# Exchanging rotary feature halves by transfers within SBUF instead of a TensorE product, in the second of two transformer blocks

**Profile.** The page is one execution under the profiler, slowest core; times in us unless marked ns, Lnnn a source line. Parts: engine busy times, 40 slices in busy tenths (PEclk is TensorE's granted clock), DMA queues, the critical chain, the costliest instruction groups (busy, mean ns, idle before and its releaser), DMA issues.

```text
span 1900.8 us, 26439 instructions
## 1 busy us (share of the span) xinstructions
PE 1890.4 (99%) x10040; PEld 1604.6 (84%) x10040; DVE 1308.5 (69%) x2228; ACT 1111.5 (58%) x1738; POOL 10.2 (1%) x24
## 2 busy tenths in 40 slices
PE   9999999999999999999999999999999999999998
PEld 7888899888888888888988888888988888988887
DVE  6555877586755575558776766556868888868887
ACT  6444766555644564456764555445757666657664
POOL 0000000000000000000000000000000000000000
PEclk9999999999999999999999999999999999999999
DMA  8555435545655455545455546554535555435552
GB/s 295 199 188 183 161 136 193 175 163 178 217 189 188 166 191 190 190 160 177 156 178 172 172 154 228 199 184 153 172 117 188 189 188 203 171 115 192 192 189 100
DMA packets 93005, 339.84 MB, mean 179 GB/s; under 512 B 10368, under 2 KB 10640, under 8 KB 92496
## 3 DMA queue, kind: packets, MB, share of 16 engines
q1 hardware_dynamic: 91152, 329.49, 50.4%
q0 software_dynamic: 1584, 8.58, 1.3%
q10 hardware_dynamic: 144, 0.09, 0.0%
HBM read 337.05 MB, written 1.06 MB: 178 GB/s over the span
## 4 chain that ended last, share of the span: by engine, by line
PE 96%; DVE 3%; DMA 1%; ACT 0%; issue 0%; DVEq 0%; SPq 0%; ACTq 0%
PE stream L1960 14%; PE stream L1962 13%; PE stream L1961 13%; PE acc L1960 9%; PE acc L1962 9%; PE acc L1961 9%; PE stream L2441 7%; PE stream L2442 4%; PE stream L1954 3%; PE stream L1955 3%; PE stream L1956 3%; PE stream L2052 1%; PE acc L2164 1%; DVE w_lo L1114 1%; PE stream L1980 1%; PE acc L2441 0%
## 5 line engine op out<-in xcount | busy, mean ns | idle before, releaser
L1114 DVE TENSOR_TENSOR w_lo<-w_raw,w_hi 128x1024 fp32r<-128x1024 f32 x623 | 758.3, 1223 | 381.4 <-ACT w_hi L585 379.6
L585 ACT ACTIVATE w_hi<-w_raw 128x1024 fp32r<-128x1024 f32 x623 | 654.9, 1055 | 393.7 <-PE stream L1962 275.5
L1960 PE MATMUL stream<-w_hi,h_both 128*128 128x512 f32 x1024 | 404.9, 395 | 0.0
L1962 PE MATMUL stream<-w_lo,h_both 128*128 128x512 f32 x1024 | 399.1, 390 | 0.0
L1961 PE MATMUL stream<-w_hi,h_both 128*128 128x512 f32 x1024 | 398.7, 389 | 0.0
L1962 PEld LDWEIGHTS stream<-w_lo,h_both 128*128 128x128 f32 x1024 | 192.2, 188 | 40.9
L1960 PEld LDWEIGHTS stream<-w_hi,h_both 128*128 128x128 f32 x1024 | 192.3, 188 | 40.5 <-DVE h_both L1582 0.8
L1961 PEld LDWEIGHTS stream<-w_hi,h_both 128*128 128x128 f32 x1024 | 192.5, 188 | 38.0
L2441 PE MATMUL stream<-h_both,w_hi 128*128 128x512 f32 x608 | 216.1, 398 | 0.0
L1960 PE MATMUL acc<-w_hi,act_hi 128*128 128x512 f32 x528 | 211.0, 400 | 0.3
L1962 PE MATMUL acc<-w_lo,act_hi 128*128 128x512 f32 x528 | 206.3, 391 | 0.0
(11 more groups left out here) (339 smaller groups left out, 2399.1 us busy)
## 6 DMA issues: line engine op xcount, KB each, us to landing
w_raw<-in_w_up SPq DMA_DIRECT2D x264, 512.0 KB, 3.3
w_raw<-in_w_mix SPq DMA_DIRECT2D x228, 512.0 KB, 3.3
w_raw<-in_w_down SPq DMA_DIRECT2D x132, 512.0 KB, 3.3
params<-in_params POOLq DMA_DIRECT2D x4, 859.5 KB, 5.3
neg_m_wide<-neg_m_rows POOLq DMA_DIRECT2D x2, 1024.0 KB, 6.2
x_residual<-in_x SPq DMA_DIRECT2D x4, 256.0 KB, 5.5
constants<-in_params POOLq DMA_DIRECT2D x2, 512.0 KB, 8.5
last_gain_bias<-in_last POOLq DMA_DIRECT2D x1, 1024.0 KB, 5.1
```

What stands on the lines that cost most here:

```text
L585: nc.scalar.activation(w_hi[:, u % RING], w_raw[:, u % RAW], ACT.Copy).then_inc(hi_ready, 1)
L1114: nc.vector.tensor_tensor(w_lo[:, u % RING], w_raw[:, u % RAW], w_hi[:, u % RING].bitcast(F32), ALU.subtract).then_inc(split_done, 1)
L1960: nc.tensor.matmul(dst, hi, w_hi[:, s, w], start=first, stop=False)
L1962: return nc.tensor.matmul(dst, hi, w_lo[:, s, w], start=False, stop=last)
```

**Old kernel.**

| | before |
|---|---|
| median of three runs | 1903.0 us |
| lowest and highest run | 1902.85 and 1903.4 us |
| profiled execution, its own time | 1902.55 us |
| span of its trace | 1900.8 us |
| TensorE busy | 1890.4 us, 99% of the span |
| VectorE busy | 1308.5 us, 69% |
| ScalarE busy | 1111.5 us, 58% |
| GpSimd busy | 10.2 us, 1% |

**Task.**

```
half = ROPE_DIM // 2                      # ROPE_DIM = 16
x1 = x[..., :half]
x2 = x[..., half:ROPE_DIM]
return concatenate([x1 * cos - x2 * sin, x1 * sin + x2 * cos, x[..., ROPE_DIM:]])
```

**Change tried.** The exchange of the two halves no longer goes through TensorE. SyncE copies, for each pair, four blocks of 8 partitions by 2 tiles (8 rows of 2 KB) from `qk` to a new buffer `rotary_swapped` within SBUF, with the halves exchanged. It issues them from the same queue as the weights, in front of load 14 (pair 0) and load 16 (pair 1) of `mixer2`, after waits for the eviction of the pair's tiles and for the clearing of the buffer. The sign moves from the matrix to the sine table, and the matrix leaves the constants. GpSimd clears the whole buffer (128x1024 float32) at the start of `mixer2`, ahead of its other two instructions. VectorE's `rotate` waits for the four transfers and multiplies the sine table into the new buffer in place; the sizes of its three instructions stay.

```diff
-                  ("mask_cols", P), ("rot_cos", T), ("rot_sin", T), ("rot_swap", P), ("inv_count", 2 * T)):
+                  ("mask_cols", P), ("rot_cos", T), ("rot_sin", T), ("inv_count", 2 * T)):
...
-        rot, _ = sb("rotated", [P, 2 * T])
+        swp, _ = sb("rotary_swapped", [P, 4, T])
...
-        swapped = sem("swapped")
+        swap_cleared = sem("swap_cleared")
+        swap_in = [sem(f"swap_in{pair}") for pair in range(2)]
...
+        SWAP_AT = (14, 16)
+        ROT = 8
...
+            def swap(l, pair):
+                sp.wait_ge(swap_cleared, l + 1)
+                sp.wait_ge(m2_evict, l * EVICTIONS + 2 + 2 * pair + 2)
+                both = slice(2 * pair, 2 * pair + 2)
+                for b in (0, 64):
+                    for to, at in ((b, b + ROT), (b + ROT, b)):
+                        sp.dma_start(swp[to:to + ROT, both], qk[at:at + ROT, both]).then_inc(swap_in[pair], 16)
...
                 for i in range(U_MIX2):
+                    if i in SWAP_AT:
+                        swap(l, SWAP_AT.index(i))
                     load(w_mix2, l * U_MIX2 + i)
...
-                    dve.wait_ge(swapped, l * 2 + pair + 1)
+                    dve.wait_ge(swap_in[pair], (l + 1) * 64)
...
-                    nc.vector.tensor_tensor(rot[:].rearrange("p (a t) -> p a t", a=2), both("rot_sin"),
-                                            side[2][:].rearrange("p (a t) -> p a t", a=2), ALU.mult)
+                    y = swp[:, 2 * pair:2 * pair + 2]
+                    nc.vector.tensor_tensor(y, y, both("rot_sin"), ALU.mult)
                     nc.vector.tensor_tensor(x, x, both("rot_cos"), ALU.mult).then_inc(dve_step, 1)
                     dve.wait_ge(dve_step, stepped())
-                    nc.vector.tensor_tensor(x, x, rot[:].rearrange("p (a t) -> p a t", a=2), ALU.add).then_inc(rot_done, 1)
+                    nc.vector.tensor_tensor(x, x, y, ALU.add).then_inc(rot_done, 1)
...
             def mixer2(l):
+                nc.gpsimd.memset(swp[:], 0.0).then_inc(swap_cleared, 1)
                 nc.gpsimd.memset(psum_t[:, :, 0:PAD], 0.0).then_inc(pads_ready, 1)
...
-                def swap(pair):
-                    pe.wait_ge(m2_evict, e0 + 2 + 2 * pair + 2)
-                    if pair > 0:
-                        pe.wait_ge(rot_done, l * 2 + pair)
-                    for j in range(2):
-                        r = nc.tensor.matmul(side[2][:, j * T:(j + 1) * T], cst[:, CC["rot_swap"]:CC["rot_swap"] + P],
-                                             qk[:, 2 * pair + j], start=True, stop=True)
-                    r.then_inc(swapped, 1)
...
-                    if i == 7:
-                        swap(0)
-                    if i == 9:
-                        swap(1)
...
-            sin[head + d] = sin[head + 8 + d] = np.sin(ang[d])
-            swap[head + 8 + d, head + d] = -1.0
-            swap[head + d, head + 8 + d] = 1.0
+            sin[head + d], sin[head + 8 + d] = -np.sin(ang[d]), np.sin(ang[d])
```

More of the change, by code:

```diff
@@ L2690, in constants @@
     ang = np.arange(T, dtype=np.float32)[None, :] * inv_freq[:, None]
-    cos, sin, swap = np.ones((P, T), np.float32), np.zeros((P, T), np.float32), np.zeros((P, P), np.float32)
+    cos, sin = np.ones((P, T), np.float32), np.zeros((P, T), np.float32)
     for head in (0, 64):
@@ L2694, in constants @@
             cos[head + d] = cos[head + 8 + d] = np.cos(ang[d])
-            sin[head + d] = sin[head + 8 + d] = np.sin(ang[d])
-            swap[head + 8 + d, head + d] = -1.0
-            swap[head + d, head + 8 + d] = 1.0
+            sin[head + d], sin[head + 8 + d] = -np.sin(ang[d]), np.sin(ang[d])
     put("rot_cos", cos)
     put("rot_sin", sin)
-    put("rot_swap", swap)
     inv = np.stack([np.repeat(1.0 / np.minimum(np.arange(T) + 1, w)[None, :], 64, axis=0) for w in (2, 4, 8, 16)])
```

**After the run.** Change in run time: +0.19%.

| | before | after |
|---|---|---|
| median | 1902.67 us (19 runs, 1901.76 to 1903.4) | 1906.34 us (19 runs, 1904.84 to 1907.94) |
| profiled execution, its own time | 1902.55 us | 1905.07 us |
| span of its trace | 1900.8 us | 1903.3 us |

The ratio is 1.0019, with a 95% interval of 1.0013 to 1.0025: 3.67 us slower, just under the 0.2% (3.8 us) that the prediction took as the bound of no difference. The time lies in the predicted range, but not in the forecast's own one of 1902.6 to 1905.0: the forecast said +0.7 and the chip says +3.7.

What follows compares the result with a forecast made beforehand. VectorE's list was taken to set the pace at the first layer's rotated scores, about level in the second. Transfers +0.2 and GpSimd's clash +0.5 made +0.7 us: 1903.25 profiled, 1903.7 median, own range 1902.6 to 1905.0; chance 0.65.

Steps and rivals of the forecast that it cites:

- the predicted range: Whole kernel: 1901.8 to 1907.0 us, a little over 8 in 10; no difference within 0.2% given 0.85.
- X: Time from tile 1's eviction until VectorE sees all four transfers of the pair: 2.9 us, bounds 2.6 to 3.5.
- TensorE arrives too early: At the first layer's rotated scores TensorE waits for VectorE's rotation, 0.28 and 0.66 us, growing to about 1.8 and 1.5.
- rival 3: TensorE was the bound after all: the removed 3.4 us come off whole, 1899.6 us; chance 0.06.
- The price of 0.86 us per exchange: On TensorE, read from matmul starts: removing four exchanges gives at most 3.4 us, 0.18% of the time.
- The step: Spacing of transfer issues on SyncE's queue: 0.43 us, bounds 0.33 to 0.47, three before the last transfer lands.
- the landing: Time for the fourth transfer to land: 1.6 us, from an 8 KB row on another queue; upper bound 2.1.
- the prediction's own formula: Both layers' change at the rotations: max(0, X - 2.24) + max(X - 3.37, -1.17), giving +0.2 us.
- The clash with GpSimd: Clearing pushes GpSimd's product onto a second VectorE step, first layer only: +0.5 us, bounds 0 to +0.62.
- Hidden parts: Load 14's delay to 1345.5, the second pair's transfers and the rotation's three instructions of unchanged size: costed at nothing.
- Rival 1: The exchange is wholly hidden and no new GpSimd clash: second layer gains 1.17 us, time 1901.8; chance 0.15.
- Rival 2: Transfers queue behind load 13 and land as weights do: 1907.3 us at the median landing, 1910.9 at 5.2; chance 0.14.

Runs made afterwards that it cites:

- Experiment 2: The changed kernel with the eight TensorE products put back (times a unit matrix, result unused), transfers kept: 1906.96 us, 1.0023 to the kernel before.
- experiment 1: The changed kernel run again with no edit: 1906.8 us, ratio 1.0020 to the kernel before.
- 6: The changed kernel with GpSimd's clearing of the buffer moved behind its mask product and three units: 1906.51 us, 1.0020 to the kernel before.
- 12: The changed kernel with each transfer carrying the query tile only, half the content: 1906.1 us, 1.0018 to the kernel before.
- experiment 4: The changed kernel with every transfer made twice, eight issues per pair, second copy to unused rows: 1912.54 us, 1.0051 to the kernel before.
- experiment 5: The changed kernel with transfers copying residual rows, waiting for no eviction, the first pair's one load earlier: 1901.31 us, 0.9993 to the kernel before.
- 3: The changed kernel with two of each pair's four transfers issued by GpSimd instead of SyncE: 1904.51 us, 1.0012 to the kernel before.

**Why the prediction was right and where it was wrong.**

The class was right by luck: 3.67 us lie just under the bound of 3.8, and in the first layer X passed the 4.5 us that the prediction itself had named as a sign of being wrong. The mechanism was right. The sizes were not, and two things that move the time were not in it.

- **TensorE arrives too early, and its products are worth nothing there.** Right: the waits grew in the first layer (forecast 1.8 and 1.5 us, 2.34 and 1.66 in the trace) and, with the rotation late, in the second too, from nothing to 0.90 and 1.64. Experiment 2 shows the products free, and rival 3 falls. The price of 0.86 us per exchange, 3.4 in all, was about right: with the waits gone from both kernels, 3.1 us show between the spans.
- **X.** The term that was mis-sized. Forecast 3 x 0.43 + 1.6 = 2.9 us; measured 4.6 and 4.1. The step was 0.83 us on average in the first layer, (1345.60 - 1343.11) / 3, and 0.67 in the second, (2.65 - 0.63) / 3; the landing was 2.0. I took the step from rows of other transfers on this queue, 0.33 to 0.47, as if it were the queue's property; it belongs to the kind of transfer, and both bounds were below it. With the measured X the prediction's own formula gives 2.4 + 0.7 = +3.1 us in place of +0.2.
- **Weights in front of the eviction.** The two first traces differ by 2.5 us and not by 3.1, because they differ in a weight load that the prediction did not look at. In the trace before, ScalarE's rounding of unit 8 waited 1.98 us for it:

```profile
1337.12 1.06 ACT L585 ACTIVATE w_hi<-w_raw 128x1024 fp32r<-128x1024 f32 x1 [1.98 <-DMA w_raw<-in_w_mix]
```

  After the change it waited 0.37, and tile 1 was evicted at 1343.01, 0.8 us earlier than before (1343.81). 3.1 less 0.8 is 2.3; the rest is that VectorE takes 0.13 us longer from the first rotation to the second in each layer (8.39 and 8.38 us before, 8.52 and 8.51 after). In experiments 1, 6 and 12 the rounding waited 1.78, 2.03 and 1.82 us, tile 1 was evicted 1.1 to 1.2 us later than in the first trace after, and the spans, 1905.2, 1904.4 and 1904.1, lie where the median's does (1906.34 less 1.75, that is 1904.6). So the load and the clock both lie between the changed kernel's first trace and its median; in which shares, executions without a trace don't show, and why the load is late in some was not tried.
- **The landing.** The 8 KB row (1.6) was the wrong neighbour, the 256 KB row on this queue (2.1) the better one. The Trainium skill, DMA: Bandwidth & Descriptors, in its section on the anatomy of one DMA, has about 2.0 us of fixed cost for another queue; the 2.00 measured here agree; with half the content it was 1.78. The Trainium skill's rule to join many small transfers (the same page, Rules for kernel authors) points the right way: twice as many cost 5.7 us more in experiment 4, though no run here joined them.
- **The clash with GpSimd.** Forecast +0.5, measured +0.2 on VectorE's list. The two long steps are there, as said (VectorE, then GpSimd):

```profile
1322.82 0.67 DVE L1131 TENSOR_SCALAR h_both<-x_residual,gains 128x128 fp32r<-128x128 f32 x1
1323.02 0.47 DVE L1140 SCALAR_TENSOR_TENSOR h_both<-x_residual,gains,h_both 128x128 fp32r<-128x128 f32 x1
...
1323.54 1.08 DVE L1131 TENSOR_SCALAR h_both<-x_residual,gains 128x128 fp32r<-128x128 f32 x1
1324.54 0.34 DVE L1140 SCALAR_TENSOR_TENSOR h_both<-x_residual,gains,h_both 128x128 fp32r<-128x128 f32 x1
```

```profile
1322.39 0.96 POOL L1920 MEMSET rotary_swapped<- 128x1024 f32 x1
...
1323.45 1.08 POOL L1923 TENSOR_TENSOR params<-params,constants 128x512 f32<-128x512 f32 x1
```

  But durations are not starts. The step behind the first long one starts 0.20 us after it, as behind an undisturbed one: the clearing delays nothing. Behind the second it starts after 1.00 us, 0.80 lost, where before 0.62 were lost (1322.65 to 1323.47, less 0.20). The net is 0.18.
- **Hidden parts.** Right: no rounding waits for load 14, the second pair's rotation waits for no transfer, the three instructions stay at 0.69 us.
- **The granted clock** I did not have at all. A longer stand can have a price behind it: 0.85 us in the trace of experiment 1, and nothing in those of 6 and 12, where the clock fell too and the scores followed one another after 8.51 us as at full clock (8.52).
- **Rival 1** falls with X. Its time for a hidden exchange was right: 1901.8 forecast, 1901.31 in experiment 5.
- **Rival 2** named the outcome's side and its size (1907.3), but not its cause: the transfers do not land as weights do. Here they landed after 2.0 us, weights after 3.1 to 5.2. X passed 4.5 in the first layer by the issues.

**What to carry to other kernels.**

When an exchange moves from an engine to transfers, take the price of an issue from a row of the same kind of transfer or leave its bound wide open: here four small copies cost four times 0.63 us in a row before a landing of 2.0, and it was their number that counted. Work taken off an engine that waits is worth nothing until the list of the engine it waits for is shortened or put off by as much; then it is worth what its starts say. When steps overlap, read a clash from the starts of the next steps, not from the length of the long one. A trace is one execution: before reading a difference of 1 us from two of them, see whether the same loads were late in both.

**What the runs showed of the hardware.**

- An issue of 8 rows within SBUF on SyncE takes 0.63 us with 16 KB or 8 KB in it, about twice that of a 512 KB load (0.33). In the first layer the second issue of the first pair started 1.11 us after the first, and again after 1.12 in experiments 1, 6 and 12; the cause was not tried.
- TensorE's granted clock can fall from 1.00 to 0.50 behind a stand: it did during or behind stands of 2.42 (experiment 2), 3.11 (12), 3.25 (1), 3.61 (6), 3.58 and 6.22 us (4), and stayed at 1.00 behind 2.34 (the changed kernel's own trace) and 2.39 (3). In experiments 6 and 12 the slow work was covered by the wait that came next; the first layers of experiments 1 and 4 lost 0.85 and 0.72 us net (9.37 and 9.24 us from scores to scores against 8.52).
